# Hyena stage: first filter weights loaded one stage earlier, and a TensorE wait and the output/decay work reordered

## Chip, core and metric

The kernel runs as one program on one core of a Trainium2 chip. The metric is device time in microseconds (us) of one execution; lower is better. All data is float32, and each float32 matmul shows as two records in the trace.

## What is computed

The program is a two-block decoder over two token groups (128 prompt tokens, 1024 latent tokens, width 1024). The first block mixes with attention and an RWKV scan, the second with a Hyena operator; each has an FFN. The change touches only the Hyena operator:

```python
def _bidir_long_conv(u, h_fwd, h_bwd, bias):
    L = u.shape[1]
    kern = jnp.concatenate([h_fwd, jnp.zeros((1, h_fwd.shape[1]), h_fwd.dtype), h_bwd[:0:-1]], axis=0)
    uf = jnp.fft.rfft(u.astype(jnp.float32), n=2 * L, axis=1)
    kf = jnp.fft.rfft(kern, axis=0)
    y = jnp.fft.irfft(uf * kf[None], n=2 * L, axis=1)[:, :L]
    return (y + u * bias).astype(u.dtype)

def _hyena_mixer(h, lp):
    z = _short_conv(h @ lp['w_in'] + lp['b_in'], lp['conv_w'], lp['conv_b'])
    x1, x2, v = jnp.split(z, 3, axis=-1)
    filt = _hyena_filters(L, lp)     # (hidden @ f_w3) * exp(-t * deltas)
    u = x1 * _bidir_long_conv(v, filt[:, 0, 0], filt[:, 0, 1], lp['bias'][0])
    u = x2 * _bidir_long_conv(u, filt[:, 1, 0], filt[:, 1, 1], lp['bias'][1])
    return u @ lp['w_out'] + lp['b_out']
```

## The kernel before

A stage is one block in which each engine runs its own instruction list, in the order in which the code writes it; semaphores join the lists and a barrier of all engines ends the stage. Nothing reorders the lists of VectorE (DVE), ScalarE (ACT), GpSimd (POOL) and SyncE (SP, which only issues DMAs here).

`stage_hyena_in` projects to z in twelve pairs of column tiles, writes z to DRAM (`z_d`, L2233), makes the filters' hidden layer `hd`, and loads the cosine tables `ft` and `it`. POOL makes the sums of weight blocks of each pair there (L511 to L522).

`stage_hyena` takes eight steps n = 0..7: four rounds of 256 channels, two convolutions each. The long convolution is done as forward transform, product and inverse, in four interleaved phases b (`ORDER` = 2, 3, 0, 1). The loop is software-pipelined: pass n of an engine's loop works on the signal of step n, on the filter's spectrum of step n+1 and on the filter itself of step n+2, so it starts at n = -2. In one pass TensorE (PE) does, in order:

- spectrum of the signal, first frequency half, "hi" and "lo" part (L2471), with the prompt's small matmuls between and behind (L2508, L2510, L2517);
- filter spectrum of n+1, first half (L2480), then the signal's second half (L2471) and the filter's second half (L2480);
- inverse from the first half, then from the second half (L2494, 32 records each);
- `make_filter(n+2, 0..3)` (L2488: hidden layer times `w3`, into banks 4 to 7), the transposes `turn` of u of step n+1 (L2577, into banks 0 to 3), and the prompt's transposes and filter (L2587, L2589).

DVE does `spectrum_1` (L2653, L2654), `out_prompt` (L2712: the prompt's output, read from bank 4), the product and `spread`, the filter's half (L2688 to L2695), the same for the second half (its last instruction L2682 releases the second inverse), then four `out_latent` (L2707: inverse times gate, one for each phase), four `window` (L2702: filter times decay factor, into `sd`), and the prompt's filter (L2744 to L2751). ACT makes the decay factors (L2615) and copies spectra and transposes out of PSUM (L2599, L2607, L2638). POOL negates one quarter of each step's `w3` (L2457) and adds the bias (L2460, L2451).

PE waits for `out_prompt` of step n ahead of the whole first filter half, though of the six banks of that half only bank 4 holds what `out_prompt` reads:

```python
                if ok(n + 1):
                    pe.wait_ge(dve_w.sem, dve_w.at(n + 1, "w3"))
                    if ok(n):
                        pe.wait_ge(act_u.sem, act_u.at(n, "c0"))
                        pe.wait_ge(dve_p.sem, dve_p.at(n, "out"))
                    filter_spectrum(n + 1, 0, "hi")
```

Of the kernel before, what the change touches and what calls it, by code (L numbers as in the profile page):

```python
# [2175 lines left out]
Q = 256  # L2176
# [3 lines left out]
RAD = 4  # L2180
# [13 lines left out]
def stage_hyena_in(k, A, consts, scratch, norm, x_stored):  # L2194
# [14 lines left out]
    wf_in, tab_in = k.sem("filter_w_in"), k.sem("tables_in")  # L2209
    summed, sums_read, reduced, sined = (k.sem(f"filter_{n}") for n in ("sums", "sums_read", "args", "sines"))  # L2210
    parts = ((0, 512), (512, 512)), ((1024, T - 1024),)
    layer_at = lambda i: divmod(i, 3) if i < 9 and i % 3 < 2 else None
    reads = lambda i: len([p for p in range(i + 1) if layer_at(p)])
    with k.nc.Block() as block:
        @block.sync
        def _(sp):
            for i in range(g.n + 2):
                if i < g.n:
                    g.load(sp, i)
                if i == 1:  # L2220
                    sp.dma_start(feat[0:33, :], consts["feat"]).then_inc(wf_in, 16)
                    for n in range(3):
                        sp.dma_start(wf[n][0:(33 if n == 0 else 64), :], A[f"hy_f_w{n}"][0]).then_inc(wf_in, 16)
                        sp.dma_start(cols[0:64, n:n + 1], A[f"hy_f_b{n}"].rearrange("l p -> p l")).then_inc(wf_in, 16)
                        sp.dma_start(cols[0:64, 3 + n:4 + n], A["hy_f_freq"][:, n, :].rearrange("l p -> p l")).then_inc(wf_in, 16)
                    sp.dma_start(k.at(PT0, 512), consts["pdft"]).then_inc(tab_in, 16)
                    sp.dma_start(k.at(TC0, 9), consts["steps"]).then_inc(tab_in, 16)
                if i == 3:
                    sp.dma_start(k.at(FT0, 4096), consts["dft"]).then_inc(tab_in, 16)
                    sp.dma_start(k.at(IT0, 4096), consts["idft"]).then_inc(tab_in, 16)  # L2230
                for j in range(2 if i >= 2 else 0):
                    sp.wait_ge(convolved, 2 * (i - 2) + j + 1)
# [46 lines left out]
        def _(dve):  # L2279
# [30 lines left out]
            for i in range(g.n):  # L2310
# [22 lines left out]
                    convolve(i, j)  # L2333
                if layer_at(i) and layer_at(i)[1]:
                    reduce()


def stage_hyena(k, A, consts, scratch, out_in):

# [32 lines left out]
    pe_t, act_t = S("pe_turned", [f"b{b}" for b in ORDER]), S("act_turned", [f"b{b}" for b in ORDER])  # L2374
    pe_p, act_p = S("pe_prompt", ["tok", "filt", "freq", "inv"]), S("act_prompt", ["win", "tok", "freq"])
    dve_p = S("dve_prompt", ["win", "prod", "out"])
    w3_in, w3_set, hd_set = [k.sem(f"hy_w3_in{o}") for o in range(2)], k.sem("hy_w3_set"), k.sem("hy_hidden_set")
    dq_in, v_in = [k.sem(f"hy_dq_in{j}") for j in range(2)], [k.sem(f"hy_v_in{j}") for j in range(2)]
    brow_in, pool_taps, pool_prompt = [k.sem(f"hy_bias_row_in{o}") for o in range(2)], k.sem("hy_bias_in_taps"), k.sem("hy_bias_in_prompt")
    g_in, stored = [k.sem(f"hy_gate_in{o}") for o in range(2)], [k.sem(f"hy_stored{j}") for j in range(2)]  # L2380
    ok = lambda n: 0 <= n < STEPS
# [1 line left out]
    with k.nc.Block() as block:  # L2383
        @block.sync
        def _(sp):
            w3v = A["hy_f_w3"][0].rearrange("p (o d n) -> p o d n", o=2, d=2)

            def load_w3(n):
                i, o = divmod(n, 2)
                c = slice(i * Q, (i + 1) * Q)  # L2390
                sp.dma_start(w3[o][0:64, 0, :], w3v[:, o, 0, c]).then_inc(w3_in[o], 16)
                sp.dma_start(w3[o][0:64, 1, :], w3v[:, o, 0, c]).then_inc(w3_in[o], 16)
                sp.dma_start(w3[o][64:128, 0, :], w3v[:, o, 1, c]).then_inc(w3_in[o], 16)

            def load_bias(n):
                i, o = divmod(n, 2)
                sp.dma_start(brow[o], A["hy_bias"][0, o:o + 1, i * Q:(i + 1) * Q]).then_inc(brow_in[o], 16)
# [9 lines left out]
                for m in range(QT):  # L2407
                    sp.dma_start(gate[o][:, m, :], z_d[8 * o + i * QT + m]).then_inc(g_in[o], 16)

            load_dq(0)  # L2410
            load_w3(0)
            load_w3(1)
            load_v(0)
            load_bias(0)
            load_bias(1)
            load_gate(0, 0)
            load_gate(0, 1)
            load_dq(1)
            load_v(1)
            for n in range(STEPS):  # L2420
                i, o = divmod(n, 2)
                if ok(n + 2):
                    sp.wait_ge(pe_p.sem, pe_p.at(n, "filt"))
                    load_w3(n + 2)
                    sp.wait_ge(pool_prompt, n + 1)
                    load_bias(n + 2)
                if o == 0 and 2 <= i + 1 < ROUNDS:
                    sp.wait_ge(act_p.sem, act_p.at(n - 1, "win"))
                    load_dq(i + 1)
                sp.wait_ge(dve_e.sem, dve_e.at(n, "b1"))  # L2430
                if i + 1 < ROUNDS:
                    load_gate(i + 1, o)
                if o == 1 and i + 2 < ROUNDS:
                    sp.wait_ge(dve_p.sem, dve_p.at(n, "out"))
                    for m in range(QT):
                        sp.dma_start(z_d[16 + i * QT + m], v[i % 2][:, m, :]).then_inc(stored[i % 2], 16)
                    sp.wait_ge(stored[i % 2], 16 * QT)
                    load_v(i + 2)
                if n == STEPS - 2:
                    sp.wait_ge(pe_f.sem, pe_f.at(STEPS - 1, "lo1"))  # L2440
                    sp.wait_ge(dve_u.sem, dve_u.at(n, "ab1"))
                    for m in range(2 * QT):
                        sp.dma_start(k.at(SD0 + m * T, T), z_d[16 + m]).then_inc(out_in, 16)
                    sp.wait_ge(pe_p.sem, pe_p.at(STEPS - 1, "filt"))
                    sp.dma_start(k.tiles(W30, KT, 128), A["hy_w_out"][0].rearrange("(k p) n -> p k n", p=128)[:, :, 0:128]).then_inc(out_in, 16)

        @block.gpsimd
        def _(pool):
# [4 lines left out]
            pool.memset(hd[64:128, 0:NP_ + 1:NP_], 0.0).then_inc(hd_set, 1)  # L2453
            for n in range(STEPS):
                o = n % 2
                pool.wait_ge(w3_in[o], 48 * (n // 2 + 1))
                pool.tensor_scalar(w3[o][64:128, 1, :], w3[o][64:128, 0, :], -1.0, None, ALU.mult).then_inc(w3_set, 1)  # L2457
                pool.wait_ge(brow_in[o], 16 * (n // 2 + 1))
                pool.wait_ge(dve_w.sem, dve_w.at(n, "w0"))
                pool.tensor_tensor(sd[0:1, 0, 0, :], sd[0:1, 0, 0, :], brow[o], ALU.add).then_inc(pool_taps, 1)  # L2460
# [5 lines left out]
        def _(pe):  # L2466
# [32 lines left out]
            for n in range(-2, STEPS):  # L2499
# [20 lines left out]
                if ok(n + 1):  # L2520
                    pe.wait_ge(dve_w.sem, dve_w.at(n + 1, "w3"))
                    if ok(n):
                        pe.wait_ge(act_u.sem, act_u.at(n, "c0"))
                        pe.wait_ge(dve_p.sem, dve_p.at(n, "out"))
                    filter_spectrum(n + 1, 0, "hi")
                    pe.wait_ge(pool_taps, n + 2)
                    filter_spectrum(n + 1, 0, "lo")
# [23 lines left out]
                if ok(n):  # L2551
                    pe.wait_ge(dve_u.sem, dve_u.at(n, "ab1"))
                    for b in ORDER:
                        inverse(n, 1, b).then_inc(pe_i.sem, 1)
                if ok(n + 2):
                    pe.wait_ge(w3_set, n + 3)
                    if ok(n + 1):
# [1 line left out]
                        pe.wait_ge(dve_f.sem, dve_f.at(n + 1, "lo1"))  # L2559
                    make_filter(n + 2, 0)  # L2560
                    make_filter(n + 2, 1)
                    pe.wait_ge(dve_w.sem, dve_w.at(n + 2, "w0"))
                    make_filter(n + 2, 2)
                    pe.wait_ge(dve_w.sem, dve_w.at(n + 2, "w1"))
                    make_filter(n + 2, 3)
                if ok(n + 1):
                    u = u_of(n + 1)
                    pe.wait_ge(v_in[((n + 1) // 2) % 2], 16 * QT * ((n + 1) // 4 + 1))
                    if not ok(n):
                        pe.wait_ge(act_f.sem, act_f.at(n + 1, "c1"))  # L2570
                    for b in ORDER:
                        if ok(n):
                            pe.wait_ge(dve_e.sem, dve_e.at(n, f"b{b}"))
                        for kt in range(2):
                            a = NP_ + RAD * 128 * kt + b
                            for m in range(QT):
                                last = pe.transpose(bank(b)[:, (kt * QT + m) * 128:(kt * QT + m + 1) * 128], u[:, m, a:a + RAD * 127 + 1:RAD], k.ident)  # L2577
                        last.then_inc(pe_t.sem, 1)
                    if ok(n):
                        pe.wait_ge(dve_p.sem, dve_p.at(n, "out"))  # L2580
                    if ok(n + 2):
# [63 lines left out]
        def _(dve):  # L2645
# [68 lines left out]
            for n in range(-2, STEPS):  # L2714
# [15 lines left out]
                    spread(n, 1)  # L2730
                if ok(n + 1):
                    filter_spectrum(n + 1, 1)
                if ok(n):
                    for b in ORDER:
                        out_latent(n, b)
                if ok(n + 2):
                    window(n + 2, 0)
                    window(n + 2, 1)
                    window(n + 2, 2)
                    window(n + 2, 3)  # L2740
                if ok(n + 1):
                    dve.wait_ge(pe_p.sem, pe_p.at(n + 1, "filt"))
                    dve.wait_ge(act_p.sem, act_p.at(n + 1, "win"))
# [21 lines left out]
def build(nc, A, consts, Y, scratch):  # L2765
    with ExitStack() as ctx:
# [19 lines left out]
        stage_ffn(k, A, 0, NormHalves(k, k.col("norm2", 0, 8), 0, 1, k.H, "n2_0"), x_d, x_stored[1],  # L2786
                  x_to=(x_d, x_stored[2]), ada=(A["ada_w"].rearrange("l (k p) n -> p l k n", p=128)[:, 1, :, :], 48))
        k.reuse_semaphores()
        stage_hyena_in(k, A, consts, scratch, NormHalves(k, k.col("norm1", 8, 8), 1, 0, k.H, "n1_1"), x_stored[2])
        out_in = k.lasting_sem("hyo_first_in")  # L2790
        stage_hyena(k, A, consts, scratch, out_in)
        k.reuse_semaphores()
        stage_hyena_out(k, A, scratch, x_stored[3], out_in)
        stage_ffn(k, A, 1, NormHalves(k, k.col("norm2", 8, 8), 1, 1, k.H, "n2_1"), x_d, x_stored[3], Y=Y)
# [109 lines left out]
```

## Time and profile before

| | us |
|---|---|
| median of 2 runs | 4764.98 (4762.56, 4767.4) |
| profiled execution: own time | 4769.66 |
| its span in the trace | 4767.8 |
| `stage_hyena_in`'s last PE matmul to the first of `stage_hyena` | 3095.9 to 3113.3 |
| `stage_hyena`, first to last PE matmul | 3113.3 to 3661.3 |
| one step | 65.2 |

Times in rows are counted from the start of the span. The profiled execution took 1.86 us more than its span, and 4.7 us more than the median. "PE" rows are matmuls, "PEld" the weight loads beside them; "SPq" rows are DMAs issued by SP.

### The profile page before, as it was taken

How to read it: one execution, taken by the hardware profiler on the slowest of the kernel's cores; microseconds unless marked ns; L12 is line 12 of the kernel's file. 1: busy time of each engine (PE TensorE's matmuls, PEld its weight loads, DVE VectorE, ACT ScalarE, POOL GpSimd, SP SyncE). 2: the span in 40 equal slices, each digit the busy share in tenths (PEclk: the TensorE clock that was granted, in tenths of full speed). 3: DMA queues.
4: the chain of work that ended last, by engine and by line, in shares of the span. 5: the costliest groups of instructions: out<-in, count | busy, mean ns of one | idle time of the engine just before them, and what ended most of it. 6: DMA issues, size and time to landing. Idle time of an engine off the chain costs nothing. (4 is left out here: it accounts for less than half of the span.)

```text
span 4767.8 us, 70505 instructions
## 1 busy us (share of the span) xinstructions
PE 4508.0 (95%) x30742; PEld 3314.0 (70%) x30742; DVE 2274.8 (48%) x3157; ACT 946.5 (20%) x1666; POOL 462.3 (10%) x372
## 2 busy tenths in 40 slices
PE   7998899889999999999999999989998999999999
PEld 6774455549999657777755567768876577777557
DVE  5662788656666233222225465568886432222001
ACT  3110377532222211111100021111110211111001
POOL 1210100000000001221100021100000012211000
PEclk9998799869999899999999999989999999999999
DMA  5341100120100121111144232111102211111214
GB/s 206 110 146 49 29 1 1 70 103 21 25 21 12 66 78 36 36 45 36 36 148 142 82 118 75 66 60 42 45 22 78 78 36 36 45 36 36 93 46 127
DMA packets 324285, 302.57 MB, mean 63 GB/s; under 512 B 57928, under 2 KB 281513, under 8 KB 323530
## 3 DMA queue, kind: packets, MB, share of 16 engines
q1 hardware_dynamic: 297242, 207.70, 14.6%
q0 software_dynamic: 12240, 52.43, 3.1%
q10 hardware_dynamic: 14496, 37.93, 2.2%
q8 instruction: 244, 4.00, 0.3%
q14 instruction: 63, 0.52, 0.0%
HBM read 236.29 MB, written 58.59 MB: 62 GB/s over the span
## 5 line engine op out<-in xcount | busy, mean ns | idle before, releaser
L551 PE MATMUL acc<-arena 128*128 128x288 f32 x7504 | 1838.1, 408 | 21.1 <-ACT arena L606 12.0
L551 PEld LDWEIGHTS acc<-arena 128*128 128x128 f32 x7504 | 1430.2, 191 | 427.3 <-issue 14.8
L664 PE MATMUL acc<-arena 128*128 128x384 f32 x1824 | 595.9, 489 | 7.6 <-PEq L126 5.0
L664 PEld LDWEIGHTS acc<-arena 128*128 128x128 f32 x1824 | 347.0, 191 | 258.5 <-issue 17.5
L816 DVE TENSOR_TENSOR arena<-acc,arena 128x576 f32<-128x576 f32 x44 | 33.3, 758 | 847.5 <-PE acc L551 847.5
L902 PE MATMUL acc<-arena 128*128 128x448 f32 (+1 forms) x1056 | 343.7, 488 | 2.6 <-PEq L777 2.6
L606 ACT ACTIVATE arena<-acc 128x576 f32<-128x576 f32 x201 | 130.7, 650 | 1079.0 <-PE acc L551 1079.0
L902 PEld LDWEIGHTS acc<-arena 128*128 128x128 f32 x1056 | 200.7, 191 | 143.6 <-issue 134.9
L1393 DVE TENSOR_REDUCE arena<-acc 128x1 f32<-128x1280 f32 (+1 forms) x144 | 195.4, 1358 | 80.9 <-PE acc L1301 65.7
L304 DVE SCALAR_TENSOR_TENSOR arena<-arena 128x512 f32<-128x512 f32 x280 | 206.3, 778 | 11.0 <-issue 0.4
L1813 PE MATMUL acc<-arena 64*64 64x128 f32 (+1 forms) x3456 | 186.6, 245 | 23.5 <-DVE arena L1964 21.4
L2480 PE MATMUL acc<-arena 128*128 128x256 f32 x768 | 173.9, 388 | 15.6 <-DVE arena L2712 14.3
L1368 ACT ACTIVATE arena<-acc,arena 128x1280 f32<-128x1280 f32 (+1 forms) x144 | 175.5, 1219 | 60.6 <-DVE arena L1393 60.5
L737 DVE SCALAR_TENSOR_TENSOR arena<-acc,arena 128x128 f32<-128x128 f32 (+1 forms) x64 | 31.6, 515 | 303.5 <-PE acc L664 303.5
L2480 PEld LDWEIGHTS acc<-arena 128*128 128x128 f32 x768 | 148.8, 195 | 38.4 <-issue 15.5
L1813 PEld LDWEIGHTS acc<-arena 64*64 64x64 f32 x3456 | 154.9, 134 | 29.1 <-DVE arena L1964 27.8
L515 POOL TENSOR_TENSOR arena<-arena 128x512 f32<-128x512 f32 x67 | 85.7, 1279 | 879.4 <-PE acc L551 879.1
L950 DVE SCALAR_TENSOR_TENSOR arena<-acc,arena 128x128 f32<-128x128 f32 (+3 forms) x32 | 15.8, 515 | 308.0 <-PE acc L902 308.0
L1298 PE MATMUL acc<-arena 32*128 32x512 f32 x256 | 151.4, 683 | 11.7 <-PEq L1176 6.5
L714 ACT ACTIVATE arena<-arena 128x384 f32<-128x384 f32 x72 | 37.7, 523 | 620.7 <-DVE arena L737 466.7
L1299 PE MATMUL acc<-arena 32*128 32x512 f32 x256 | 151.4, 683 | 0.0
L511 POOL TENSOR_TENSOR arena<-arena 128x512 f32<-128x512 f32 x67 | 89.5, 1336 | 572.2 <-PE acc L551 484.2
(335 smaller groups left out, 5627.9 us busy)
## 6 DMA issues: line engine op xcount, KB each, us to landing
arena<-in_ffn_w SPq DMA_DIRECT2D x88, 512.0 KB, 5.1
arena<-in_ffn_w SPq DMA_DIRECT2D x22, 1408.0 KB, 7.0
arena<-in_ada_w POOLq DMA_DIRECT2D x24, 1024.0 KB, 5.6
arena<-scratch_x_d ACTq DMA_DIRECT2D x32, 576.0 KB, 9.2
arena<-in_ada_w ACTq DMA_DIRECT2D x8, 2048.0 KB, 10.0
scratch_z_d<-arena SPq DMA_DIRECT2D x28, 576.0 KB, 7.8
arena<-scratch_z_d SPq DMA_DIRECT2D x28, 576.0 KB, 5.0
scratch_x_d<-arena POOLq DMA_DIRECT2D x24, 576.0 KB, 4.0
```

Of the source, the lines that this page charges most:

```text
L304: last = dve.scalar_tensor_tensor(out=acc, in0=slab[:, kt - k0, :], scalar=scale, in1=acc, op0=ALU.mult, op1=ALU.add)
L511: pool.tensor_tensor(s[1], a["A21"], a["A22"], ALU.add).then_inc(self.s_made[1], 1)
L551: last = pe.matmul(self.k.bank(bank + h, QC), left[:, q, :], right[:, q, h * QC:(h + 1) * QC], start=(q == 0 and p not in self.ON_TOP), st ...
L606: act.activation(self.kept[p], self.acc(p), ACT.Copy).then_inc(self.copied[p], 1)
L664: last = pe.matmul(k.bank(3 * (m % 2) + tc, TC), weight(m, kt), src(kt)[:, cols(tc)], start=(kt == 0), stop=(kt == n_k - 1))
L902: last = pe.matmul(k.bank(bank(i, part), width(i)), weight, act_t[:, kt, cols(i, part)], start=(kt == 0), stop=(kt == FT - 1))
L1298: pe.matmul(k.psum[:, at:at + SWAP_LO], qk[rows, h // 2, cols(n)], kc[rows, h // 2, 0:SWAP_LO], start=True, stop=True)
L1299: pe.matmul(k.psum[:, at + SWAP_LO:at + SWAP_LO + SWAP_N], q2[other, h // 2, 128 * b:128 * b + 128], qk[other, 4 + h // 2, NP_:NP_ + SWAP_ ...
L1368: act.activation(map_of(n, m)[:, 0:keys_of(n)], k.psum[:, 1536 * m:1536 * m + keys_of(n)], ACT.Exp, bias=nmax[:, at:at + 1], accum_out=rsu ...
L1393: dve.tensor_reduce(nmax[:, at:at + 1], k.psum[:, 1536 * m:1536 * m + keys_of(n)], AX.X, ALU.max, negate=True).then_inc(maxed.sem, 1)
L1813: last = pe.matmul(k.psum[half(h), at + lo:at + hi], m[half(h), u, :], src, start=True, stop=True)
L2480: last = pe.matmul(bank(at)[:, e * Q:(e + 1) * Q], ft[:, c, b, kt, f * 128:(f + 1) * 128], sd[:, 2 * b + kt, e, :], start=(kt == 0), stop= ...
```

## The change

Three edits, with nothing computed differently:

1. The decay constants (`dq`, both buffers) and `w3` of the first two steps are loaded by SP in `stage_hyena_in`, behind the weight loads of pair 5, and POOL negates their quarter there, behind its last sums. `stage_hyena` begins with the loads of v instead.
2. The wait for `out_prompt` moves from ahead of the first filter half to just ahead of the matmuls into bank 4.
3. DVE runs two `out_latent`, two `window`, two `out_latent`, two `window`; PE runs `make_filter` 0 and 1, two transposes groups, `make_filter` 2 and 3, two groups.

```diff
+                if i == 5:
+                    for o in range(2):
+                        sp.dma_start(k.at(DQ0 + Q * o, Q), consts["deltas"][:, o * Q:(o + 1) * Q]).then_inc(dq_in[o], 16)
+                        load_w3(sp, A, w3, w3_in, o)
...
         def _(pool):
             g.sums(pool)
+            for n in range(2):
+                if n:
+                    pool.wait_ge(w3_set, n)
+                else:
+                    pool.wait_ge(g.s_made[3], g.n)
+                negate_w3(pool, w3, w3_in, w3_set, n)
...
-            load_dq(0)
-            load_w3(0)
-            load_w3(1)
             load_v(0)
             load_bias(0)
             load_bias(1)
             load_gate(0, 0)
             load_gate(0, 1)
-            load_dq(1)
             load_v(1)
...
                 for at, b, c0, c1 in plan:
+                    if at == 4 and f == 0 and ok(m - 1):
+                        pe.wait_ge(dve_p.sem, dve_p.at(m - 1, "out"))
...
                         pe.wait_ge(act_u.sem, act_u.at(n, "c0"))
-                        pe.wait_ge(dve_p.sem, dve_p.at(n, "out"))
...
                     make_filter(n + 2, 0)
                     make_filter(n + 2, 1)
+                if ok(n + 1):
+                    pe.wait_ge(v_in[((n + 1) // 2) % 2], 16 * QT * ((n + 1) // 4 + 1))
+                    if not ok(n):
+                        pe.wait_ge(act_f.sem, act_f.at(n + 1, "c1"))
+                    for b in ORDER[0:2]:
+                        turn(b)
+                if ok(n + 2):
                     pe.wait_ge(dve_w.sem, dve_w.at(n + 2, "w0"))
                     make_filter(n + 2, 2)
                     pe.wait_ge(dve_w.sem, dve_w.at(n + 2, "w1"))
                     make_filter(n + 2, 3)
                 if ok(n + 1):
...
+                    for b in ORDER[2:4]:
+                        turn(b)
...
-                if ok(n):
-                    for b in ORDER:
-                        out_latent(n, b)
-                if ok(n + 2):
-                    window(n + 2, 0)
-                    window(n + 2, 1)
-                    window(n + 2, 2)
-                    window(n + 2, 3)
+                for half in range(2):
+                    if ok(n):
+                        for b in ORDER[2 * half:2 * half + 2]:
+                            out_latent(n, b)
+                    if ok(n + 2):
+                        window(n + 2, 2 * half)
+                        window(n + 2, 2 * half + 1)
```

Below, semaphores go by the name of an earlier stage's holder of the same number, so the names differ between the kernels. First PE at the start of the first filter half. Before, with `ada_rows_kept` for DVE's prompt semaphore, `x_in8` for ACT's spectrum copy, `x_copied` for DVE's windows:

```order
L2517 MATMUL acc<-arena 128x128 x3
L2480 MATMUL acc<-arena 128x256 [waits ada_rows_kept,x_in8,x_copied]
L2480 MATMUL acc<-arena 128x256 x11
L2480 MATMUL acc<-arena 128x256 [waits v_ready]
L2480 MATMUL acc<-arena 128x256 x11
```

Now, with `proj_row_shifted` for DVE's prompt semaphore, `cond_silu` and `mod_ready` for the other two:

```order
L2535 MATMUL acc<-arena 128x128 x3
L2498 MATMUL acc<-arena 128x256 [waits cond_silu,mod_ready]
L2498 MATMUL acc<-arena 128x256 x7
L2498 MATMUL acc<-arena 128x256 [waits proj_row_shifted]
L2498 MATMUL acc<-arena 128x256 x3
L2498 MATMUL acc<-arena 128x256 [waits v_ready]
```

The prompt wait now stands behind eight matmuls. Second, DVE behind the second filter half, before (L2707 `out_latent`, L2702 `window`):

```order
L2695 TENSOR_TENSOR arena<-arena 128x2x256
L2707 TENSOR_TENSOR arena<-acc,arena 128x2x256 [waits ada_slab_in0] x4
L2702 TENSOR_TENSOR arena<-acc,arena 128x1024 [waits x_turned,cond_silu] x4
L2744 TENSOR_TENSOR arena<-acc,arena 128x512 [waits ada_rows,mod_ready]
```

and now (L2733 `out_latent`, L2728 `window`):

```order
L2721 TENSOR_TENSOR arena<-arena 128x2x256
L2733 TENSOR_TENSOR arena<-acc,arena 128x2x256 [waits ada_rows] x2
L2728 TENSOR_TENSOR arena<-acc,arena 128x1024 [waits ada_slab_in3,ada_slab_in2] x2
L2733 TENSOR_TENSOR arena<-acc,arena 128x2x256 [waits ada_rows] x2
L2728 TENSOR_TENSOR arena<-acc,arena 128x1024 [waits ada_slab_in3,ada_slab_in2] x2
L2769 TENSOR_TENSOR arena<-acc,arena 128x512 [waits proj_row_scaled,proj_mix_self]
```

Two windows now stand ahead of the last two outputs.

## Rows read from the trace of the kernel before

**Rows 1.** The page: busy time, share of the span and instructions of each engine.

```profile
PE 4508.0 (95%) x30742; PEld 3314.0 (70%) x30742; DVE 2274.8 (48%) x3157; ACT 946.5 (20%) x1666; POOL 462.3 (10%) x372
```

**Rows 2.** Busy time by engine in two whole steps: length, PE, PEld, DVE, ACT, POOL.

```profile
3155.68:3220.88 65.20, 63.03 (x277) 53.39 (x276) 54.75 (x58) 11.59 (x19) 2.28 (x3) 0.97 0.07 22
3351.26:3416.47 65.21, 61.35 (x277) 52.22 (x276) 54.75 (x58) 11.58 (x19) 2.28 (x3) 1.00 0.07 18
```

**Rows 3.** Timeline of PE, step 3: start, length, instruction, [idle before and releaser].

```profile
3359.44 3.62 PE L2471 MATMUL acc<-arena 128*128 128x256 f32 x16
3362.90 1.05 PE L2517 MATMUL acc<-arena 128*128 128x128 f32 x8
3366.00 10.60 PE L2480 MATMUL acc<-arena 128*128 128x256 f32 x48 [2.05 <-DVE arena L2712]
...
3393.70 7.07 PE L2494 MATMUL acc<-arena 128*128 128x256 f32 x32
3402.58 7.17 PE L2494 MATMUL acc<-arena 128*128 128x256 f32 x32 [1.81 <-DVE arena L2682]
3409.59 7.04 PE L2488 MATMUL acc<-arena 128*128 128x512 f32 x16
```

**Rows 4.** Timeline of DVE, same step; it has no idle from L2653 to L2707.

```profile
3363.17 1.22 DVE L2653 TENSOR_TENSOR arena<-acc,arena 128x1024 f32<-128x1024 f32 x1 [0.70 <-PE acc L2471]
...
3365.44 0.41 DVE L2712 TENSOR_TENSOR arena<-acc,arena 128x256 f32<-128x256 f32 x1
...
3381.68 1.21 DVE L2689 TENSOR_TENSOR arena<-acc,arena 128x1024 f32<-128x1024 f32 x1
...
3401.84 0.68 DVE L2682 TENSOR_TENSOR arena<-arena 128x512 f32<-128x512 f32 x1
...
3407.48 4.05 DVE L2707 TENSOR_TENSOR arena<-acc,arena 128x512 f32<-128x512 f32 x4
3411.52 1.22 DVE L2702 TENSOR_TENSOR arena<-acc,arena 128x1024 f32<-128x1024 f32 x1
```

**Rows 5.** Timeline of PE in steps 0, 6 and 7: the same instructions behind waits.

```profile
3170.41 12.29 PE L2480 MATMUL acc<-arena 128*128 128x256 f32 x48 [2.04 <-DVE arena L2712]
3598.54 7.17 PE L2494 MATMUL acc<-arena 128*128 128x256 f32 x32 [2.17 <-DVE arena L2682]
3652.56 8.77 PE L2494 MATMUL acc<-arena 128*128 128x256 f32 x32 [5.36 <-DVE arena L2682]
```

**Rows 6.** Stretches behind PE waits of 3.06, 4.31, 5.36 us: length, busy, granted clock.

```profile
965.20:968.60 3.40, 3.40 (x13) 0.64 0.00 0
950.70:954.10 3.40, 3.40 (x8) 0.50 1.02 412
3656.00:3659.40 3.40, 3.40 (x17) 1.00 0.00 0
```

**Rows 7.** Timeline of all engines at the start of `stage_hyena`.

```profile
3108.27 0.10 POOL L2453 MEMSET arena<- 64x2 f32 x1 [38.89 <-POOLq L2214]
...
3110.52 1.70 ACT L2615 ACTIVATE arena<-arena 128x256 f32<-128x256 f32 x4 [0.97 <-DMA arena<-const_deltas]
3112.30 0.85 POOL L2457 TENSOR_SCALAR arena<-arena 64x256 f32<-64x256 f32 x1 [3.93 <-DMA arena<-in_hy_f_w]
3113.29 8.71 PE L2488 MATMUL acc<-arena 128*128 128x512 f32 x16 [17.39 <-POOL arena L2457]
3116.89 1.23 DVE L2702 TENSOR_TENSOR arena<-acc,arena 128x1024 f32<-128x1024 f32 x1 [11.90 <-PE acc L2488]
```

**Rows 8.** Timeline of `stage_hyena_in`: SP at pair 5, POOL and DVE at its end.

```profile
2873.53 1.01 SPq L494 DMA_DIRECT2D arena<-in_hy_w_in  x2
2881.06 5.28 SPq L2233 DMA_DIRECT2D scratch_z_d<-arena  x2
...
3066.55 1.69 DVE L2319 TENSOR_TENSOR arena<-arena 128x576 f32<-128x576 f32 x1
3067.59 1.79 POOL L522 TENSOR_TENSOR arena<-arena 128x512 f32<-128x512 f32 x1
3093.71 0.75 DVE L2319 TENSOR_TENSOR arena<-arena 128x576 f32<-128x576 f32 x1
```

More of the change, by code:

```diff
@@ L2211, in stage_hyena_in @@
     parts = ((0, 512), (512, 512)), ((1024, T - 1024),)
+    w3_in, w3_set, dq_in = [k.sem(f"hy_w3_in{o}") for o in range(2)], k.sem("hy_w3_set"), [k.sem(f"hy_dq_in{j}") for j in range(2)]
+    w3 = [k.tiles(W30 + 512 * o, 2, Q) for o in range(2)]
     layer_at = lambda i: divmod(i, 3) if i < 9 and i % 3 < 2 else None
@@ L2335, in _, with load_w3, negate_w3, stage_hyena @@
                     reduce()
-def stage_hyena(k, A, consts, scratch, out_in):
+    return w3_in, w3_set, dq_in
+def load_w3(sp, A, w3, w3_in, n):
+    i, o = divmod(n, 2)
+    w3v, c = A["hy_f_w3"][0].rearrange("p (o d n) -> p o d n", o=2, d=2), slice(i * Q, (i + 1) * Q)
+    sp.dma_start(w3[o][0:64, 0, :], w3v[:, o, 0, c]).then_inc(w3_in[o], 16)
+    sp.dma_start(w3[o][0:64, 1, :], w3v[:, o, 0, c]).then_inc(w3_in[o], 16)
+    sp.dma_start(w3[o][64:128, 0, :], w3v[:, o, 1, c]).then_inc(w3_in[o], 16)
+def negate_w3(pool, w3, w3_in, w3_set, n):
+    o = n % 2
+    pool.wait_ge(w3_in[o], 48 * (n // 2 + 1))
+    pool.tensor_scalar(w3[o][64:128, 1, :], w3[o][64:128, 0, :], -1.0, None, ALU.mult).then_inc(w3_set, 1)
+def stage_hyena(k, A, consts, scratch, out_in, early):
+    w3_in, w3_set, dq_in = early
     ft = k.at(FT0, 4096).rearrange("p (c b k n) -> p c b k n", c=2, b=RAD, k=2)
@@ L2376, in stage_hyena @@
     dve_p = S("dve_prompt", ["win", "prod", "out"])
-    w3_in, w3_set, hd_set = [k.sem(f"hy_w3_in{o}") for o in range(2)], k.sem("hy_w3_set"), k.sem("hy_hidden_set")
-    dq_in, v_in = [k.sem(f"hy_dq_in{j}") for j in range(2)], [k.sem(f"hy_v_in{j}") for j in range(2)]
+    hd_set, v_in = k.sem("hy_hidden_set"), [k.sem(f"hy_v_in{j}") for j in range(2)]
     brow_in, pool_taps, pool_prompt = [k.sem(f"hy_bias_row_in{o}") for o in range(2)], k.sem("hy_bias_in_taps"), k.sem("hy_bias_in_prompt")
@@ L2385, in _ @@
         def _(sp):
[L2386 to L2393, printed above, removed]
             def load_bias(n):
@@ L2423, in _ @@
                     sp.wait_ge(pe_p.sem, pe_p.at(n, "filt"))
-                    load_w3(n + 2)
+                    load_w3(sp, A, w3, w3_in, n + 2)
                     sp.wait_ge(pool_prompt, n + 1)
@@ L2455, in _ @@
                 o = n % 2
-                pool.wait_ge(w3_in[o], 48 * (n // 2 + 1))
-                pool.tensor_scalar(w3[o][64:128, 1, :], w3[o][64:128, 0, :], -1.0, None, ALU.mult).then_inc(w3_set, 1)
+                if n >= 2:
+                    negate_w3(pool, w3, w3_in, w3_set, n)
                 pool.wait_ge(brow_in[o], 16 * (n // 2 + 1))
@@ L2554, in _, with turn @@
                         inverse(n, 1, b).then_inc(pe_i.sem, 1)
+                if ok(n + 1):
+                    u = u_of(n + 1)
+                def turn(b):
+                    if ok(n):
+                        pe.wait_ge(dve_e.sem, dve_e.at(n, f"b{b}"))
+                    for kt in range(2):
+                        a = NP_ + RAD * 128 * kt + b
+                        for m in range(QT):
+                            last = pe.transpose(bank(b)[:, (kt * QT + m) * 128:(kt * QT + m + 1) * 128], u[:, m, a:a + RAD * 127 + 1:RAD], k.ident)
+                    last.then_inc(pe_t.sem, 1)
                 if ok(n + 2):
@@ L2561, in _ @@
                     make_filter(n + 2, 1)
+                if ok(n + 1):
+                    pe.wait_ge(v_in[((n + 1) // 2) % 2], 16 * QT * ((n + 1) // 4 + 1))
[4 more added lines that the diff above has]
+                if ok(n + 2):
                     pe.wait_ge(dve_w.sem, dve_w.at(n + 2, "w0"))
@@ L2566, in _ @@
                 if ok(n + 1):
[L2567 to L2570, printed above, removed]
-                    for b in ORDER:
-                        if ok(n):
[L2573 to L2578, printed above, removed]
+                    for b in ORDER[2:4]:
+                        turn(b)
                     if ok(n):
@@ L2732, in _ @@
                     filter_spectrum(n + 1, 1)
-                if ok(n):
-                    for b in ORDER:
-                        out_latent(n, b)
-                if ok(n + 2):
-                    window(n + 2, 0)
-                    window(n + 2, 1)
-                    window(n + 2, 2)
-                    window(n + 2, 3)
+                for half in range(2):
+                    if ok(n):
+                        for b in ORDER[2 * half:2 * half + 2]:
[3 more added lines that the diff above has]
+                        window(n + 2, 2 * half + 1)
                 if ok(n + 1):
@@ L2788, in build @@
         k.reuse_semaphores()
-        stage_hyena_in(k, A, consts, scratch, NormHalves(k, k.col("norm1", 8, 8), 1, 0, k.H, "n1_1"), x_stored[2])
+        early = stage_hyena_in(k, A, consts, scratch, NormHalves(k, k.col("norm1", 8, 8), 1, 0, k.H, "n1_1"), x_stored[2])
         out_in = k.lasting_sem("hyo_first_in")
-        stage_hyena(k, A, consts, scratch, out_in)
+        stage_hyena(k, A, consts, scratch, out_in, early)
         k.reuse_semaphores()
```

## Prediction

> **What bounds the kernel now.** I read the page first: PE is busy 95% of the span, DVE 48% [rows 1]. Averages over a whole network say little about a change in one stage, and the chain of waits ends in the last FFN, so it doesn't reach this stage either. The view that counts is busy time per step: a step of `stage_hyena` lasts 65.2 us, PE is busy 61 to 63 of them, DVE 54.75, ACT 11.6 [rows 2]. Both are near the bound, so the question is which of them sets which part. The two timelines answer it, with step 3 as the sample.
>
> From L2653 at 3363.17 to the end of L2682 at 3402.52 DVE works without a gap, and PE waits for exactly that end: it starts the second inverse at 3402.58 [rows 3, 4]. So these 39.4 us are **DVE's**. From 3402.58 PE runs second inverse, `make_filter`, transposes, prompt and the signal's spectrum to the end of the "lo" part, and DVE's next L2653 waits for that (the 0.70 us idle in front of it is this same wait one step earlier) [rows 3, 4]. With a period of 65.2 these are 25.8 us, **PE's**. Inside DVE's part PE has slack, and takes it in two waits: 2.05 us for `out_prompt` at 3366.00, and 1.81 us for L2682 at 3402.58 [rows 3].
>
> One more thing shows. The same first filter half takes 12.29 us behind a wait of 2.04 us in step 0, and 10.60 us behind 2.05 us in step 3 [rows 3, 5]; the granted clock of step 0 averages 0.97, that of step 3 1.00 [rows 2]. So in step 0 PE fell to its lower clock level (1.2 GHz in place of 2.4) behind the wait, which cost 1.7 us, inside slack there. Steps 1 and 2 do as step 0; steps 4, 5 and 6 as step 3.
>
> **Edit 2, the moved wait.** `out_prompt` ends at 3365.44 + 0.41 = 3365.85; PE is ready at 3362.90 + 1.05 = 3363.95. Eight matmuls now go first, 16 of the 48 records, 10.60/3 = 3.5 us, to 3367.5. So the 2.05 us wait goes entirely [rows 3, 4]. What is late next: everything up to the first inverse moves 2.05 earlier. Its filter half into the upper banks starts at about 3386.5 and needs L2689, which ends at 3382.89; nothing else of DVE is nearer [rows 3, 4]. The first inverse then ends at 3400.77 - 2.05 = 3398.7, and PE waits for L2682 until 3402.58. DVE hasn't moved. The two waits become one: 2.05 + 1.81 = 3.86 us, and the gain of the step is **0**. In steps 0 to 2, where the short wait left 0.5 us for the second, the sum is 0.5 + 2.04 + 1.7, about 4.2.
>
> But this one wait stands just ahead of PE's own part. What the clock loses there is on the path. Behind waits of 1.81 and 2.17 us the second inverse took 7.17 us, so at full clock; behind 5.36 it took 8.77, which is 1.60 more, and 3.4 us into that work the clock was 1.00 again [rows 3, 5, 6]. Behind 3.06 us the clock was 0.64, behind 4.31 us 0.50 [rows 6]. 3.86 to 4.2 lies between these two. So I expect the fall in nearly every step. Its price: at most 1.7 (step 0's filter half), at least 0 (as behind 2.17); at the 0.64 row, 3.4 x 0.36 = 1.2 us. I take **1.6**, from the same instructions behind 5.36 us. The wait is removed in the passes n = 0 to 6: 7 x 1.6 = **+11.2 us**, bounds 0 and 7 x 1.7 = 11.9.
>
> The Trainium skill, "TensorE: Matmul & The Clock Gate", section "HAM oscillation — how this bites in real kernels", describes this shape: a wait ahead of each tile re-throttles TensorE and each tile starts cold. The rows agree from 3.06 us on, and disagree among themselves at 2.04; by its rule alone every one of the seven steps would pay.
>
> **Edit 3, the two halves.** Count from the end of L2682 as 0, at full clock. PE: inverse to 7.0, `make_filter` 0 and 1 to 10.5 (7.04 for all four, but the next instruction follows after 6.88, so 1.72 each) [rows 3]. DVE: the filter half until 5.0, `out_latent` 2 and 3 until 7.0 (4.05/4 each), then idle for `make_filter` 0 at 8.8; `window` 0 to 10.0, `window` 1 (behind `make_filter` 1) 10.6 to 11.8, `out_latent` 0 and 1 to 13.9, `window` 2 and 3 to 16.3 [rows 4]. PE: transposes of 2 and 3 (0.5 each) to 11.5, `make_filter` 2 to 13.3, `make_filter` 3 to 15.0 (needs `window` 1 at 11.8), transposes of 0 and 1 to 16.0 (need 13.9). Before, it reached the same point with the same work and no wait: `make_filter` 2 started right behind 1. So the order gives **0**: the windows it brings forward were late only behind PE. It costs 0 as long as `out_latent` 1 is done before PE wants it, with 15.0 - 13.9 = 1.1 us in hand; the lower clock lengthens PE's side, not DVE's, so the cover holds. `window` 3 ends 1 us later, but is wanted only behind the signal's first spectrum part. SP's gate loads wait for `out_latent` 1 and go out 5 us later, for a gate that is used two steps on.
>
> **Edit 1, the early loads.** PE's first matmul is at 3113.29, released by POOL's negation at 3112.30, which itself waited 3.93 us for its load. The barrier is over at 3108.27, when POOL's memset runs [rows 7]. Now only the memset (0.10) stands ahead of PE: start at about 3108.5, **-4.8 us**. Next on the path: DVE's first window needs ACT's factors. ACT waited 0.97 us for the decays; its first two factors take half of 1.70 us, so without the load they are there before 3110.6. PE's two matmuls took until 3116.89 - 3113.29 = 3.6 us at the lower clock, so DVE starts at 3108.5 + 3.6 = 3112.1, and ACT is covered [rows 7]. How long PE stays at the lower level there may differ: 1.7 us either way. Where the loads and negations go: SP has 2873.53 + 1.01 to 2881.06, 6.5 us, between pair 5's weights and its next store; eight issues at 0.6 fit. POOL ends its sums at 3069.4 and then sat idle for 38.9 us [rows 7, 8]; two negations are 2 x 0.85. They run beside DVE: L2319 took 1.69 us beside POOL's L522 and 0.75 alone [rows 8], so DVE may lose up to 2 x 0.85 of work that is done by 3079; it isn't wanted again until 3092. Cost 0. The Trainium skill, "SBUF — State Buffer", section "SBUF: two separate sides", says that DVE with two SBUF inputs and GpSimd lock each other out for whole instructions; that would also come to at most those two negations.
>
> **Sum.** -4.8 + 0 + 0 + 11.2 = **+6.4 us**. On the profiled execution's span that is 4767.8 + 6.4 = 4774.2, its own time 4776.1; that execution lay 4.7 above the median, so against the median I forecast 4764.98 + 6.4 = **4771 us**, 0.13% slower and nothing that a 2% bound can tell from no change.
>
> **Rivals.**
> - *The clock holds.* If a 3.86 us wait goes like those of 2.17 and of 2.05 in step 3, only edit 1 is left: 4765 - 4.8 = 4760. For it: four of seven waits of 2.05 did nothing. Against: every row from 3.06 up fell. 0.10.
> - *It falls in half of the steps or for half the time* (price 0.8, as part of the lower stretch can lie in the wait itself): 4765 - 4.8 + 5.6 = 4766. 0.25.
> - *Edit 1 doesn't do what it says*: another wait (table load, instruction fetch behind the barrier) holds PE until 3113: 4771 + 4.8 = 4776. For it only that PE started nothing between 3108.3 and 3113.3; but its releaser is named. 0.05.
> - *The halves cost*: `out_latent` 1 is later than I count and PE waits for it, say 1 us in each of 6 steps: 4777. It decides once DVE loses more than the 1.1 us in hand. 0.04.
> - *Slower by more than the bound*: the wait leaves PE at 1.2 GHz for its whole part, 25.8 us doubled in seven steps, +180 us: 4950. It would need the clock not to come back while PE works without a gap. Against it: 1.00 again 3.4 us behind the 5.36 us wait [rows 6]. 0.01.
>
> The forecast has the remaining 0.55.
>
> **How the numbers follow.** The cases from 4760 to 4777 hold 0.99. The two runs shown lie 2.4 us either side of their median, which I add: low 4760.2 - 2.4 = 4758, high 4777 + 2.4 = 4779; with the uncertain 1.7 at the start the high end goes to 4780. Faster than 2% would need 95 us, more than all waits of this stage together: 0.01. Slower 0.01, the last rival. The same 0.98.
>
> **What the changed profile would show.** No PE idle in front of the first filter half, and 3.8 to 4.3 us in front of the second inverse, released by DVE. That inverse 8.4 to 8.9 us long in place of 7.17, granted clock near 0.5 at its start. The first filter half 10.5 us in all steps. A step of 66.8 us in place of 65.2, DVE's part unchanged at 39.4. PE's first matmul 0.2 us behind POOL's memset. DVE idle about 1.8 us between the two pairs of L2733 and L2728. I am wrong if the inverse stays at 7.17, if the step shortens (then DVE's part wasn't DVE's), or if PE waits in front of the transposes.

## Result and profile after: 0.45% slower

| | median | range, runs |
|---|---|---|
| before | 4767.27 us | 4756.09 to 4777.5, 14 |
| changed | 4785.31 us | 4771.92 to 4805.92, 15 |

The ratio is 1.0045, 95% interval [1.0032, 1.0058], that is +21 us (the two medians lie 18.0 us apart). I had forecast +6.4 us and a high end of 4780. The change is slower, within the 2% bound, and outside my range.

Whole times of one kernel scatter by 20 to 35 us, so the two profiles are compared by stage; each stage length below is that of one profiled execution. `stage_hyena`, from POOL's memset to the first matmul of the next stage (L664), takes 3664.07 - 3108.27 = 555.80 us before and 3687.15 - 3114.28 = 572.87 after: **+17.1 us**. The part of the network behind that matmul took 1103.73 and 1103.95 us, so it is as before; the 6.0 us by which the stage starts later are there already at the start of `stage_hyena_in` (2749.8 and 2755.8), ahead of everything that was changed.

PE's timeline in step 3 of the changed kernel answers to [rows 3]:

```profile
3374.22 1.05 PE L2535 MATMUL acc<-arena 128*128 128x128 f32 x8
3375.11 10.53 PE L2498 MATMUL acc<-arena 128*128 128x256 f32 x48
3385.47 7.07 PE L2487 MATMUL acc<-arena 128*128 128x256 f32 x32
3392.38 10.52 PE L2498 MATMUL acc<-arena 128*128 128x256 f32 x48
3402.74 7.07 PE L2512 MATMUL acc<-arena 128*128 128x256 f32 x32
3413.90 10.13 PE L2512 MATMUL acc<-arena 128*128 128x256 f32 x32 [4.09 <-DVE arena L2708]
3423.87 3.61 PE L2506 MATMUL acc<-arena 128*128 128x512 f32 x8
3427.31 1.11 PE L2581 MATMUL acc<-arena 128*128 128x128 f32 x8
```

The wait ahead of the first filter half is gone, that half takes 10.53 us, and one wait of 4.09 us stands ahead of the second inverse. The inverse then takes 10.13 us in place of 7.17. All seven steps show it: waits of 4.09 to 4.45 us, inverses of 9.95 to 10.13. The seven inverses together take 70.6 us, 20.4 more than 7 x 7.17.

Two stretches by engine (length, PE, PEld, DVE, ACT, POOL, granted clock), against [rows 2]: a step is 68.2 us.

```profile
3155.29:3223.51 68.22, 64.12 (x279) 54.36 (x277) 52.87 (x57) 11.57 (x19) 2.29 (x3) 0.95 0.01 4
3360.01:3428.26 68.25, 64.16 (x278) 54.37 (x277) 54.78 (x59) 11.57 (x19) 2.28 (x3) 0.95 0.06 21
```

The granted clock of PE around the wait of step 0, which lies between 3205.08 and 3209.18 (length, busy, clock):

```profile
3207.00:3208.00 1.00, 0.00 (x0) 1.00 0.00 0
3208.00:3209.18 1.18, 0.00 (x0) 0.62 0.00 0
...
3213.18:3214.18 1.00, 1.00 (x4) 0.50 0.00 0
3214.18:3215.18 1.00, 1.00 (x4) 0.53 0.00 0
3215.18:3216.18 1.00, 1.00 (x6) 1.00 0.00 0
```

PEclk 0.50 is TensorE's lower level, 1.2 GHz, and a value between 0.50 and 1.00 is a stretch in which the clock changed. The clock falls inside the wait (0.62 over 1.18 us: at about 3208.3) and is back only near 3215.1. Some 6 us of work lie at the lower level, so 3 us are lost, nearly twice what I took.

The start of the stage, against [rows 7]:

```profile
3114.28 0.10 POOL L2469 MEMSET arena<- 64x2 f32 x1 [36.23 <-POOLq L2216]
...
3114.28 1.28 ACT L2641 ACT_TABLE_LOAD   x1 [19.45 <-PEq L2216]
...
3114.47 9.63 PE L2506 MATMUL acc<-arena 128*128 128x512 f32 x16 [12.57 <-POOL arena L2469]
...
3118.28 1.23 DVE L2728 TENSOR_TENSOR arena<-acc,arena 128x1024 f32<-128x1024 f32 x1 [7.28 <-PE acc L2506]
```

PE starts 0.19 us behind the memset, in place of 5.02: -4.8 us as forecast. But its first four filters take 9.63 us in place of 8.71, so 3.9 remain.

### The profile page after: what moved, and what is told of

Its sections match the earlier page's. It is cut to its first block and busy times, and to the rows that moved or that the text cites. A ratio compares the mean times of both kernels' runs of the same rounds, so it can differ in the third digit from the quotient of the medians.

```text
span 4791.1 us, 70507 instructions
## 1 busy us (share of the span) xinstructions
PE 4523.8 (94%) x30742; PEld 3328.7 (69%) x30742; DVE 2274.9 (47%) x3157; ACT 945.5 (20%) x1666; POOL 463.2 (10%) x372
## 3 DMA queue, kind: packets, MB, share of 16 engines
q1 hardware_dynamic: 297242, 207.70, 14.6%
## 5 line engine op out<-in xcount | busy, mean ns | idle before, releaser
L551 PEld LDWEIGHTS acc<-arena 128*128 128x128 f32 x7504 | 1430.6, 191 | 427.4 <-issue 14.8
L664 PE MATMUL acc<-arena 128*128 128x384 f32 x1824 | 596.6, 489 | 7.6 <-PEq L126 5.0
L664 PEld LDWEIGHTS acc<-arena 128*128 128x128 f32 x1824 | 347.3, 191 | 259.0 <-issue 18.4
L902 PEld LDWEIGHTS acc<-arena 128*128 128x128 f32 x1056 | 200.8, 191 | 143.5 <-issue 134.8
L1393 DVE TENSOR_REDUCE arena<-acc 128x1 f32<-128x1280 f32 (+1 forms) x144 | 195.3, 1358 | 86.8 <-PE acc L1301 70.6
L2512 PE MATMUL acc<-arena 128*128 128x256 f32 x512 | 138.9, 439 | 46.2 <-DVE arena L2708 34.1
L515 POOL TENSOR_TENSOR arena<-arena 128x512 f32<-128x512 f32 x67 | 85.8, 1280 | 879.6 <-PE acc L551 879.2
L2498 PE MATMUL acc<-arena 128*128 128x256 f32 x768 | 168.3, 379 | 1.3 <-DVE arena L2728 1.3
L1298 PE MATMUL acc<-arena 32*128 32x512 f32 x256 | 153.3, 691 | 11.7 <-PEq L1176 6.5
L2512 PEld LDWEIGHTS acc<-arena 128*128 128x128 f32 x512 | 114.3, 225 | 69.7 <-DVE arena L2708 37.4
L2498 PEld LDWEIGHTS acc<-arena 128*128 128x128 f32 x768 | 145.3, 190 | 21.4 <-DVE arena L2728 2.0
```

Of the source, the lines that this page charges most:

```text
L515: pool.tensor_tensor(s[2], s[1], a["A11"], ALU.subtract).then_inc(self.s_made[2], 1)
L551: last = pe.matmul(self.k.bank(bank + h, QC), left[:, q, :], right[:, q, h * QC:(h + 1) * QC], start=(q == 0 and p not in self.ON_TOP), st ...
L664: last = pe.matmul(k.bank(3 * (m % 2) + tc, TC), weight(m, kt), src(kt)[:, cols(tc)], start=(kt == 0), stop=(kt == n_k - 1))
L902: last = pe.matmul(k.bank(bank(i, part), width(i)), weight, act_t[:, kt, cols(i, part)], start=(kt == 0), stop=(kt == FT - 1))
L1298: pe.matmul(k.psum[:, at:at + SWAP_LO], qk[rows, h // 2, cols(n)], kc[rows, h // 2, 0:SWAP_LO], start=True, stop=True)
L1393: dve.tensor_reduce(nmax[:, at:at + 1], k.psum[:, 1536 * m:1536 * m + keys_of(n)], AX.X, ALU.max, negate=True).then_inc(maxed.sem, 1)
```

## Experiments

All ratios are to the kernel before on the same chip. "Stage" is the length defined above, from one profiled execution of each. "Idle" matmuls are matmuls whose results are never read.

| run | ratio, 95% interval | median us | stage us |
|---|---|---|---|
| e1 moved wait only | 1.0022 [1.0009, 1.0036] | 4786.35 | 575.98 |
| e2 changed, wait back | 0.9995 [0.9982, 1.0008] | 4769.36 | 555.38 |
| e3 early loads only | 0.9987 [0.9974, 0.9999] | 4764.91 | 552.85 |
| e4 changed, 8 idle matmuls in the wait | 0.9987 [0.9974, 1.0000] | 4765.13 | 552.77 |
| e5 the same with 2 | 1.0041 [1.0025, 1.0057] | 4786.41 | 572.86 |
| e6 the same with 4 | 1.0001 [0.9986, 1.0016] | 4768.62 | 555.79 |
| e7 2 idle matmuls outside the wait | 1.0043 [1.0021, 1.0065] | 4783.01 | 572.98 |
| e8 late combine | 0.9966 [0.9954, 0.9978] | 4748.54 | 538.22 |
| e9 late combine, wait back | 0.9989 [0.9972, 1.0007] | 4763.87 | 549.42 |
| e10 late combine, no halves | 0.9995 [0.9979, 1.0011] | 4763.83 | 552.34 |

(Before on the same chips: median 4768.74 for e1 to e4, 4770.59 for e5 to e8, 4770.35 for e9 and e10.)

### e1, e2, e3: which edit costs

e1 is the kernel before with edit 2 alone; e2 the changed kernel without edit 2; e3 the changed kernel without edits 2 and 3.

```diff
-                        pe.wait_ge(dve_p.sem, dve_p.at(n, "out"))
+                    if at == 4 and f == 0 and ok(m - 1):
+                        pe.wait_ge(dve_p.sem, dve_p.at(m - 1, "out"))
```

> Only the moved prompt wait, on the kernel before. Theory A (the merged wait ahead of the second inverse lowers TensorE's clock in its own part): a step of 68.2 us in place of 65.2, the second inverse about 10.1 us behind a wait of about 4.1, seven times: +21 us on the kernel before, 4788, ratio 1.0044. It is then slower than the full change by the 4.8 us of the early loads. Theory B (the halves cost the time, not the wait): step 65.2, ratio 1.000.

> The changed kernel with the prompt wait where it was, so early loads and halves alone. Theory A: step 65.2, second inverse 7.2, the two waits of 2.05 and 0.5 to 1.8 us back, and only the early loads' gain: -4.8 us, 4762, ratio 0.999. Theory B (the halves cost): step still near 68, ratio 1.0045.

> Only the early loads and negations. PE's first matmul of the stage 0.2 us behind POOL's memset in place of 5.0 us: -4.8 us, ratio 0.999. Rival (the longer SP and POOL lists delay the stage before): 0 or a loss, with the last store of that stage later.

Edit 2 alone lengthens the stage by 20.2 us. The ratio of e1, 1.0022, is half of what I expected, and the expected 1.0044 lies outside its interval, though its median lies 17.6 above. The scatter of whole times limits it, and I rest on the stage. PE in e1, the second inverse of steps 0, 1, 2, 4 and 5:

```profile
3216.15 9.71 PE L2496 MATMUL acc<-arena 128*128 128x256 f32 x32 [4.11 <-DVE arena L2683]
...
3283.89 9.97 PE L2496 MATMUL acc<-arena 128*128 128x256 f32 x32 [4.11 <-DVE arena L2683]
...
3351.91 10.09 PE L2496 MATMUL acc<-arena 128*128 128x256 f32 x32 [4.10 <-DVE arena L2683]
...
3488.21 10.21 PE L2496 MATMUL acc<-arena 128*128 128x256 f32 x32 [4.09 <-DVE arena L2683]
...
3556.45 10.22 PE L2496 MATMUL acc<-arena 128*128 128x256 f32 x32 [4.10 <-DVE arena L2683]
```

The waits are equal, yet over steps 0 to 5 the price (what the inverse takes beyond 7.17) rises from 2.54 to 3.05 us by ever smaller amounts; in step 6, behind a wait of 4.45 us, it is 2.88. So the price depends on more than the wait. e7 comes back to this.

Second inverse of step 0 in e2:

```profile
3202.38 7.17 PE L2510 MATMUL acc<-arena 128*128 128x256 f32 x32 [1.82 <-DVE arena L2707]
```

Without edit 2 (e2) the stage is 0.4 us shorter than before and the inverse is back at 7.17 in step 0: theory A stands, theory B falls. Step 4 is an exception: there the inverse took 8.86 us behind 2.01, and the step 67.19. With the slower first filters (0.9 us) this is why the expected 4.8 us did not show. Its undisturbed step is 3231.09 - 3165.79 = 65.30 us; without the halves too (e3), 3298.45 - 3233.23 = 65.22. The halves thus cost 0.1 us a step here. e3 gains 2.95 us of stage, less than 4.8 because of the slower first filters (9.60 us) and of a fall of the clock in step 6: the inverse took 8.86 behind 2.17 us, where before 2.17 us did nothing.

### e4, e5, e6: the wait filled by degrees

```diff
+                if ok(n) and ok(n + 1):
+                    for r in range(8):
+                        pe.matmul(bank(4)[:, 0:Q], ft[:, 0, 0, 0, 0:128], ft[:, 0, 0, 1, :], start=True, stop=True)
                 if ok(n):
                     pe.wait_ge(dve_u.sem, dve_u.at(n, "ab1"))
```

> The changed kernel with eight idle matmuls (128x256 into the free bank 4, results never read) between first and second inverse, about 3.5 us of PE work inside the wait. Theory A: the wait shrinks from 4.1 to about 0.6 us, the clock stays at 1.00, the second inverse is back at 7.2 and the step at 65.2: 21 us faster than the changed kernel although PE does more, ratio to before 0.999. Rival (the inverse is slow for another reason, its data or bank traffic with DVE): inverse still 10.1, step 68.2, ratio 1.0045.

> The changed kernel with two idle matmuls (0.9 us) in the wait ahead of the second inverse, so a wait of about 3.2 us in place of 4.1. Theory A (what counts is the length of the wait): the clock still falls; second inverse still well above 7.2. Between 8.4 and 10.1 us, step 66.5 to 68.3. Rival (any matmul in the wait keeps the clock): 7.2.

> Four idle matmuls (1.7 us), a wait of about 2.4 us. Theory A: near the edge, since 2.17 us did nothing before and 2.05 us fell in part of the steps: second inverse 7.2 in some steps and 8.9 to 10 in others, mean step 65.3 to 66.8. Rival as for the run with two: 7.2 in all.

Second inverse of step 0 in e4, e5 and e6, and of step 3 in e6:

```profile
3202.67 7.17 PE L2512 MATMUL acc<-arena 128*128 128x256 f32 x32 [0.64 <-DVE arena L2711]
```

```profile
3189.96 10.07 PE L2512 MATMUL acc<-arena 128*128 128x256 f32 x32 [3.24 <-DVE arena L2711]
```

```profile
3211.31 7.17 PE L2512 MATMUL acc<-arena 128*128 128x256 f32 x32 [2.37 <-DVE arena L2711]
...
3407.28 8.86 PE L2512 MATMUL acc<-arena 128*128 128x256 f32 x32 [2.38 <-DVE arena L2711]
```

With 3.5 us of useless work PE does more and the stage is 20.1 us shorter than the changed kernel's. This shows that the idle time itself is the cause of the fall; the rival (data or bank traffic) would have left the inverse at 10.1. Waits of 3.24 to 3.6 us (e5) cost as much as 4.1: the inverse took 9.92 to 10.11. Waits of 2.37 to 2.72 (e6) cost nothing in five steps and 1.69 in two. Both expectations held.

### e7: is the price fixed?

```diff
+                    if ok(n):
+                        for r in range(2):
+                            pe.matmul(bank(4)[:, 0:Q], ft[:, 0, 0, 0, 0:128], ft[:, 0, 0, 1, :], start=True, stop=True)
                     make_filter(n + 2, 0)
```

> The changed kernel with two idle matmuls (0.87 us) not in the wait but in TensorE's own part, just ahead of make_filter 0, in six passes. Theory C (the price is not fixed: the step settles at one length, 68.25, and the price is what is left of it): step still 68.2 to 68.3 with the second inverse shortened to about 9.2 us, total as the changed kernel. Rival D (a fixed price of 2.9 us each time): step 69.1, inverse 10.1, total 5 us above the changed kernel.

Neither holds fully. The stage is 572.98 us, 0.1 longer than the changed kernel's for 6 x 0.87 = 5.2 us of added work on the path. Over six steps the mean is (3603.01 - 3191.71)/6 = 68.55 us, against 68.32 in the changed kernel. But the price doesn't settle. The seven inverses took 10.07, 9.68, 8.86, 9.57, 8.86, 9.54 and 8.86 us; here are steps 0 to 2:

```profile
3191.71 10.07 PE L2512 MATMUL acc<-arena 128*128 128x256 f32 x32 [4.10 <-DVE arena L2711]
...
3260.77 9.68 PE L2512 MATMUL acc<-arena 128*128 128x256 f32 x32 [4.10 <-DVE arena L2711]
...
3329.67 8.86 PE L2512 MATMUL acc<-arena 128*128 128x256 f32 x32 [4.33 <-DVE arena L2711]
```

A fixed price is excluded. The granted clock shows what the price consists of. PE in e7 at step 0 and at step 2 (length, busy, clock):

```profile
3190.50:3191.00 0.50, 0.00 (x0) 0.78 0.00 0
3191.00:3197.50 6.50, 5.79 (x14) 0.50 0.00 0
3197.50:3198.00 0.50, 0.50 (x4) 0.90 0.00 0
...
3329.67:3330.50 0.83, 0.83 (x4) 1.00 0.00 0
3330.50:3331.00 0.50, 0.50 (x4) 0.72 0.00 0
3331.00:3334.00 3.00, 3.00 (x9) 0.50 0.00 0
3334.00:3334.50 0.50, 0.50 (x4) 0.86 0.00 0
```

In step 0 the clock fell at about 3190.8, inside the wait, and was back at 3197.6: 5.9 us of this lie behind the start of the inverse at 3191.71, and half of them, 2.9, is the price. In step 2, behind a wait of 4.33 us, it fell only at 3330.7, when the inverse had run for 1 us, and was back at 3334.1: half of 3.4 is 1.7, and 1.69 was measured. Read in steps of half a microsecond, all falls around the first filter halves and second inverses of the twelve traces, behind waits of up to 5.5 us, are like this. Where the clock fell at most 0.3 us ahead of the work or within it, it stayed down for 3.4 us; where it fell 0.6 to 3.1 us ahead of the work, for 6.8 us.

The same reading accounts for e1. Its seven falls lie 68.3 us apart, while its first steps took 67.75 and 68.02. So each fall came nearer to the start of its inverse (1.66 us ahead in step 0, 0.63 in step 5), more of the 6.8 us lay in the work, and the price and the step grew until the step was as long as the distance of the falls. This is read from the traces; why the clock falls at these moments was not isolated.

### e8, e9, e10: shorten VectorE's part

The adds that finish the first filter half are needed one step later only. Their input goes to the spectrum buffer of the other parity, free since `product(n, 0)`, and they run behind the release of the second inverse:

```diff
+                side = tb if f else kd[(m + 1) % 2][0]
...
                 if ok(n + 1):
+                    combine_filter(n + 1, 0)
                     filter_spectrum(n + 1, 1)
```

> A version to beat both: the changed kernel with the four adds that finish the first half of the filter's spectrum (2.4 to 2.6 us of VectorE) moved from VectorE's own part to behind the release of the second inverse, their input kept in a free spectrum buffer. Theory A and the split of the step: VectorE's part 39.4 to 36.8, the wait ahead of the second inverse 3.9 to about 1.3, clock 1.00, step 62.7: 7 x 2.6 = 18 us less than with the early loads alone, about 4746, ratio 0.995 to 0.996. Rival (the adds are late for someone behind the release: out_latent or the windows): step above 63.5.

> The late combine, but with the prompt wait back ahead of the whole first filter half. With VectorE's own part at 36.9 us, TensorE is nearly the bound, so the 2.05 us wait is no longer cover for anything: step 61.3 + 2.05 = 63.4 us plus 0 to 1.7 us where the clock falls behind it, against 62.7 with the wait moved. Expected total 5 to 12 us above the late combine, ratio to before 0.998 to 0.999. If it equals the late combine, the moved wait is worth nothing there either.

> The late combine without the two halves (four outputs, then four windows, as before). The step was 65.3 us with halves and 65.2 without, in the runs without a fallen clock, so 62.6 in place of 62.7: 0.7 us less over seven steps, within noise of the late combine, ratio to before 0.996 to 0.997. Rival (the halves bring something once VectorE has the adds behind the release): step above 63.2, since output 1 now comes 2.6 us later and the windows behind it.

e8, step 2 by engine, and the second inverse of steps 3 and 6:

```profile
3318.65:3381.37 62.72, 61.20 (x276) 52.26 (x277) 54.60 (x58) 11.57 (x19) 2.29 (x3) 1.00 0.07 23
```

```profile
3381.37 7.17 PE L2512 MATMUL acc<-arena 128*128 128x256 f32 x32 [1.52 <-DVE arena L2708]
...
3570.08 8.86 PE L2512 MATMUL acc<-arena 128*128 128x256 f32 x32 [1.86 <-DVE arena L2708]
```

The step is 62.72 us, as expected, the wait 1.5, the clock 1.00. In step 6 the clock fell behind only 1.86 us. The kernel is faster than before and than the changed one: ratio 0.9966, interval [0.9954, 0.9978], a little less gain than the 0.995 to 0.996 that I expected. Its stage is 14.6 us shorter than that of e3, against 18 expected.

In e9 the 2.05 us wait is back and on the path. First filter half of steps 1 and 4:

```profile
3249.29 10.60 PE L2496 MATMUL acc<-arena 128*128 128x256 f32 x48 [2.05 <-DVE arena L2743]
...
3442.66 12.29 PE L2496 MATMUL acc<-arena 128*128 128x256 f32 x48 [2.05 <-DVE arena L2743]
```

So a step is 3249.29 - 3185.96 = 63.33 us where the clock holds, and 3442.66 - 3377.64 = 65.02 where it falls, and the stage is 11.2 us longer than that of e8. In e10 my expectation failed and the rival won. The row is PE's `make_filter` 2 in step 4:

```profile
3463.38 3.82 PE L2506 MATMUL acc<-arena 128*128 128x512 f32 x8 [2.06 <-DVE arena L2725]
```

It waits for `window` 0, which now stands behind the late adds and four outputs, in all six steps: a step is 3450.70 - 3385.64 = 65.06 us. The halves, worth -0.1 us a step in e2, are worth 2.3 us a step here.

## Why the prediction was wrong

- **What bounds the step** was right: DVE's part to the end of the second `spread`, PE's from the second inverse. e4 and e8 both rest on it.
- **Edit 2, the wait moves and isn't saved**: right, though the two sizes forecast, about 4.2 us in steps 0 to 2 and 3.86 in the others, were 4.09 to 4.45 in all. PE gained 2.28 us ahead of the second inverse, not 2.05: without the wait the first filter half starts 0.89 us after L2535 starts, where it started 3.10 us after L2517, and takes 0.07 less. With 1.81 this is 4.09. In steps 0 to 2 of before the second wait was 0.1 us, not the 0.5 I took (the two inverses of step 0 span 14.37 us, of which 7.07 and 7.17 are work), so 0.1 + 2.28 + 1.7 gives the same 4.1. That the wait lowers the clock on the path in all seven steps was right too.
- **The price of the fall failed.** The step was "I take 1.6, from the same instructions behind 5.36 us", with 1.7 as its upper bound. Measured: 2.8 to 3.0 each, 20.4 us for the seven in place of 11.2. I took one sample as a constant, and it was of the cheaper kind: behind the 5.36 us the clock fell only 0.15 us ahead of the work and was down for 3.4 us, in the seven steps 0.8 to 1.2 us ahead and for 6.8 us. The same instruction in the same place, in the last step, gave 8.69 us behind 5.45 (e3), 9.18 behind 4.95 (changed) and 9.63 behind 4.50 (e2). The trace of before had the warning, at the wait nearest in length, 4.31 us, whose work began at 950.68. I read the clock for 3.4 us there [rows 6] and stopped; one view further it was

```profile
953.00:955.00 2.00, 2.00 (x5) 0.50 1.01 408
955.00:956.00 1.00, 1.00 (x4) 0.56 0.67 267
956.00:957.00 1.00, 1.00 (x6) 1.00 0.06 23
```

  so lower until about 955.9: 5.2 us of work, a price of 2.6. Seven of these are 18.2, and with -4.8 the sum would have been +13.4. The upper bound had to come from this row, and the high end of the range with it.
- **Edit 1**: PE's start was right to 0.1 us; the first filters' 0.9 us at the lower clock was within the 1.7 I left open, yet not in the sum. SP and POOL were hidden as said, POOL with 2.58 us for the two negations in place of 1.7: from `stage_hyena_in`'s first matmul to POOL's memset both kernels take 358.5 us.
- **Edit 3**: forecast 0, measured 0.1 us a step (e2 against e3), so 0.7 in all. DVE's idle time ahead of the first window was 4.08 us, not 1.8, because PE's part had become slower. In e8 against e10 it is worth 14.1 us of stage, a side that my account of it, right for the kernel as it was, did not look for.
- The sum with measured terms: -3.9 + 20.4 + 0.7 = +17.2, and the stage grew by 17.1.
- The rivals "it falls in half of the steps" and "the clock holds" are excluded by the seven inverses, "edit 1 doesn't do what it says" by PE's start 0.19 us behind the memset, "the halves cost" by e2, where PE waited for `out_latent` only once, 0.25 us in step 6 (before it did too), and "slower by more than the bound" by the clock's return after 6 us of work.

## What to carry to other kernels

A wait of TensorE that is slack can still be costly if it is gathered into one place: two waits of 2 us inside VectorE's part were nearly free, one of 4 us at the head of TensorE's own part cost 3 us more. Before moving a wait, find what stands behind the merged wait and whether it is on the path, and read the granted clock until it is back at 1.00, at several waits. Edits that bring nothing because another engine sets the part may pay once that engine's part is shorter: only with the late adds did the moved wait (0.6 to 2.3 us a step) and the halves (2.3) show.

## What the runs showed of the hardware

- TensorE's lower level (1.2 GHz) can outlast the wait by 6 us of unbroken work (3209.18 to about 3215.1), while behind waits of 2.04 us in [rows 5] it cost 1.7 us.
- The clock fell behind waits of 2.4 to 2.7 us in two of seven steps (e6), behind 3.24 to 3.6 us in all seven (e5), and once behind 1.86 us (e8), while 2.17 us (before) and 2.44 us (e6) did nothing. So the length of the wait alone doesn't decide it in this range.
- Equal waits gave prices from 2.54 to 3.05 us (e1), and added work of 5.2 us changed the stage by 0.1 us (e7). The price is half of the time at the lower level that lies behind the start of the work; that time lasted 3.4 or 6.8 us, by where the clock fell. The Trainium skill, "TensorE: Matmul & The Clock Gate", section "What's actually happening", says that the point at which the clock rises varies by about 500 ns. Here it varied more: in the same instructions it lay 3.1 us (last step of e3) to 6.2 us (step 5 of e1) behind the start of the work, and the measurement decides.
